# Bias products in place in one ring of four pairs, values three pairs behind scores, two loads at other places

## What was changed

Four edits. `PTr2` goes; `PT2` has four pairs in the same bytes, ScalarE writes the exponential into it and VectorE multiplies it there. ScalarE waits for PV of the pair four earlier (`pv >= i - 7`), and VectorE for the exponential alone. Below unit 98, PV of a pair stands behind S of the pair three later; by unit 100 the distance is as before. The residual of block 1 is loaded at the third `CO` tile of block 0 instead of the fifth `CU` tile; those of other blocks stay. `KL` of the pairs 8 to 11 is issued one pair of heads before its use, not three.

```diff
     if a == 2:
-        add(2 * NU * (pi - 3), "KL")
+        add(2 * NU * (pi - 1), "KL")
...
-            unit = P.add("S", a=a, i=i, H=H, s=s, p=p, blocks=blocks, j=j, hh=hh, bank=bank, use=use, inside=False, two=two,
-                         ptr_free=P.pm.get(i - 4, 0))
+            unit = P.add("S", a=a, i=i, H=H, s=s, p=p, blocks=blocks, j=j, hh=hh, bank=bank, use=use, inside=False, two=two)
...
-        upto = idx - 2 if idx < alone - 2 else idx
+        upto = idx - 4 if idx < alone - 4 else idx - 2 if idx < alone - 2 else idx
...
+        if not B and m == 2:
+            load_resid(P, 1)
...
-        if B < 7 and m == 4:
+        if 0 < B < 7 and m == 4:
             load_resid(P, B + 1)
...
-    PTr2 = [A.take(2048) for _ in range(2)]
-    PTr = [t[:, 512 * h:512 * h + 512] for t in PTr2 for h in range(2)]
-    PT2 = [A.take(2048) for _ in range(2)]
+    PT2 = [A.take(2048) for _ in range(4)]
...
-                if k["ptr_free"]:
-                    ew.wait_ge(S["p_mul"], k["ptr_free"])
+                if i >= 8:
+                    ew.wait_ge(S["pv"], i - 7)
...
-                if i >= 4:
-                    ew.wait_ge(S["pv"], i - 3)
-                o, x, c = (PT2[i // 2 % 2], PTr2[i // 2 % 2], 2) if k["two"] else (PT[i % 4], PTr[i % 4], 1)
+                o, c = (PT2[i // 2 % 4], 2) if k["two"] else (PT[i % 8], 1)
...
-                e.tensor_tensor(out=o, in0=x, in1=y, op=ALU.mult).then_inc(S["p_mul"], 1)
+                e.tensor_tensor(out=o, in0=o, in1=y, op=ALU.mult).then_inc(S["p_mul"], 1)
```

More of the change, by code:

```diff
@@ L1017, in pe @@
                             ew.wait_ge(S["o_cp"], H - 1)
-                pt = PT[i % 4]
+                pt = PT[i % 8]
                 r, n = k["blocks"][0]
@@ L1165, in act @@
                 ew.wait_ge(S["sc"], i + 1)
-                if k["ptr_free"]:
-                    ew.wait_ge(S["p_mul"], k["ptr_free"])
+                if i >= 8:
+                    ew.wait_ge(S["pv"], i - 7)
                 if k["two"]:
-                    e.activation(out=PTr2[i // 2 % 2], in_=ps[:, (b - 1) * 512:(b + 1) * 512], func=AF.Exp).then_inc(S["mb%d" % b], 1)
+                    e.activation(out=PT2[i // 2 % 4], in_=ps[:, (b - 1) * 512:(b + 1) * 512], func=AF.Exp).then_inc(S["mb%d" % b], 1)
                 else:
-                    e.activation(out=PTr[i % 4], in_=bank(b), func=AF.Exp).then_inc(S["mb%d" % b], 1)
+                    e.activation(out=PT[i % 8], in_=bank(b), func=AF.Exp).then_inc(S["mb%d" % b], 1)
             elif kind == "ON":
@@ L1362, in dve @@
                 ew.wait_ge(S["mb%d" % k["bank"]], k["use"] + 1)
-                if i >= 4:
-                    ew.wait_ge(S["pv"], i - 3)
-                o, x, c = (PT2[i // 2 % 2], PTr2[i // 2 % 2], 2) if k["two"] else (PT[i % 4], PTr[i % 4], 1)
+                o, c = (PT2[i // 2 % 4], 2) if k["two"] else (PT[i % 8], 1)
                 if k["p"] == 2:
-                    o, x = [t.rearrange("p (b w q) -> p b w q", b=4 * c, w=2) for t in (o, x)]
+                    o = o.rearrange("p (b w q) -> p b w q", b=4 * c, w=2)
                     y = bass.AP(tab.tensor, tab.offset + 64 * (k["a"] % 2), [list(tab.ap[0]), [0, 4 * c], [128, 2], [1, 64]])
                 else:
-                    o, x = [t.rearrange("p (b q) -> p b q", b=2 * c) for t in (o, x)]
+                    o = o.rearrange("p (b q) -> p b q", b=2 * c)
                     y = bass.AP(tab.tensor, tab.offset, [list(tab.ap[0]), [0, 2 * c], [1, 256]])
-                e.tensor_tensor(out=o, in0=x, in1=y, op=ALU.mult).then_inc(S["p_mul"], 1)
+                e.tensor_tensor(out=o, in0=o, in1=y, op=ALU.mult).then_inc(S["p_mul"], 1)
             elif kind == "ON":
```

## What the kernel has to compute

```
a = rms_norm(x);  u, q, k, v = a @ w_in
A = multiscale pooling of u (windows 2, 4, 8, 16), a linear map per group
for (window, dilation) in ((128, 1), (512, 4), (2048, 16)):     # 8 heads of 64
    scores = rms_norm(q) / 8 . rms_norm(k) + T5 bias(head, distance)
    acc, sum  over keys t - i * dilation, i = 0 .. window / dilation
B = (sum of the three accs) / (sum of the three sums)
h = x + concat(A, B) @ w_out
y = h + relu(rms_norm(h) @ w_up)^2 @ w_down
```

## Where the time went without the edit

| | us |
|---|---|
| median of 3 runs | 1597.94 (1595.95 to 1600.68) |
| the profiled execution | 1603.32 |
| its span, slowest core (5) | 1601.6 |
| the other cores | 1583.8 to 1598.6 |
| TensorE busy | 1535.4 (96%) |
| VectorE, ScalarE, GpSimd busy | 811.1, 735.9, 206.4 |

### Profiler output for the unedited kernel

How to read it: one execution, slowest core, us unless ns; L and a number is a source line. 1 busy time by engine, 2 the same in 40 slices (tenths; PEclk the granted TensorE clock), 3 DMA queues, 4 the chain that set the end, 5 groups by cost and what they waited for, 6 DMA issues and landing times.

```text
span 1601.6 us, 31526 instructions; the slowest of 8 cores (1583.8 to 1601.6 us)
## 1 busy us (share of the span) xinstructions
PE 1535.4 (96%) x10128; PEld 819.2 (51%) x10128; DVE 811.1 (51%) x1248; ACT 735.9 (46%) x1179; POOL 206.4 (13%) x272
## 2 busy tenths in 40 slices
PE   5999999997889899999999999999999999999999
PEld 2444444447745555655555555555555544444444
DVE  3378777775755454555454445444444532333322
ACT  2867966667855443544354335434443421321210
POOL 1436565560010000000000000000000000000000
PEclk9999999998989999999999999999999999999999
DMA  8879989978989888867695667668666665756553
GB/s 185 199 147 148 162 142 147 194 144 216 231 134 234 212 211 229 224 203 191 184 274 157 203 201 211 195 189 257 171 181 182 182 203 184 240 155 188 167 158 116
DMA packets 172892, 302.46 MB, mean 189 GB/s; under 512 B 40064, under 2 KB 73984, under 8 KB 169152
## 3 DMA queue, kind: packets, MB, share of 16 engines
q1 hardware_dynamic: 162416, 268.52, 59.1%
q0 software_dynamic: 9024, 31.62, 14.9%
q10 hardware_dynamic: 1296, 0.31, 0.1%
HBM read 291.59 MB, written 59.27 MB: 219 GB/s over the span
## 4 chain that ended last, share of the span: by engine, by line
PE 86%; DMA 5%; issue 3%; DVE 2%; ACT 2%; SPq 1%; POOL 0%; DVEq 0%; ACTq 0%; POOLq 0%
PE ps L1084 27%; PE ps L1069 27%; PE ps L975 14%; PE ps L1051 7%; PE ps L937 3%; DMA arena<-xT 2%; PE ps L1039 2%; PE ps L1033 1%; PE ps L929 1%; PE ps L1026 1%; DMA ksc<-arena 1%; PE ps L948 1%; PE ps L980 1%; ACT arena L1169 1%; DMA arena<-vsc 1%
## 5 line engine op out<-in xcount | busy, mean ns | idle before, releaser
L1084 PE MATMUL ps<-arena 128*128 128x512 bf16 x2048 | 468.6, 379 | 0.4 <-DVE arena L1400 0.2
L1069 PE MATMUL ps<-arena 128*128 128x512 bf16 x2048 | 466.2, 382 | 0.0
L1069 PEld LDWEIGHTS ps<-arena 128*128 128x128 bf16 x2048 | 199.0, 99 | 220.7 <-issue 7.9
L1084 PEld LDWEIGHTS ps<-arena 128*128 128x128 bf16 x2048 | 197.6, 98 | 216.9 <-issue 1.1
L1412 DVE TENSOR_TENSOR arena<-arena 128x512 bf16<-128x512 f32 x256 | 177.4, 693 | 221.2 <-ACT arena L1212 220.1
L975 PE MATMUL ps<-arena 128*128 128x512 bf16 (+1 forms) x1280 | 285.7, 374 | 2.4 <-DVE arena L1244 2.4
L1212 ACT ACTIVATE arena<-ps 128x512 f32<-128x512 f32 x256 | 152.8, 597 | 277.7 <-PE ps L1069 267.3
L1372 DVE TENSOR_TENSOR arena<-arena 128x512 bf16<-128x512 bf16 (+1 forms) x333 | 154.2, 467 | 223.4 <-ACT arena L1171 184.1
L937 PE MATMUL ps<-arena 128*128 128x64 bf16 (+1 forms) x1536 | 234.6, 212 | 13.8 <-ACT arena L1171 6.3
L1171 ACT ACTIVATE arena<-ps 128x512 bf16<-128x512 f32 x282 | 157.1, 594 | 187.3 <-PE ps L937 181.4
L975 PEld LDWEIGHTS ps<-arena 128*128 128x128 bf16 x1280 | 122.8, 98 | 147.0 <-issue 3.8
(11 more groups left out here) (77 smaller groups left out, 1172.0 us busy)
## 6 DMA issues: line engine op xcount, KB each, us to landing
arena<-wup_bf SPq DMA_DIRECT2D x256, 256.0 KB, 4.1
arena<-wdn_bf SPq DMA_DIRECT2D x256, 256.0 KB, 3.7
arena<-vsc SPq DMA_DIRECT2D x50, 384.0 KB, 7.3
arena<-xT SPq DMA_DIRECT2D x8, 2048.0 KB, 11.6
arena<-wo_bf SPq DMA_DIRECT2D x64, 256.0 KB, 3.3
out<-arena SPq DMA_DIRECT2D x64, 256.0 KB, 2.2
arena<-vsc SPq DMA_DIRECT2D x80, 192.0 KB, 5.3
arena<-xT POOLq DMA_DIRECT2D x22, 512.0 KB, 10.3
```

The source lines that it names most:

```text
L1069: t = e.matmul(bank(k["bank"]), lhsT=wring[k["wt"] % NW][:, j, :], rhs=cT[:, j, :], start=j == 0, stop=j == 7)
L1084: t = e.matmul(bank(k["bank"]), lhsT=wring[k["wt"] % NW][:, j, :], rhs=ffT[:, 8 * q + j, :], start=q + j == 0, stop=q == 3 and j == 7)
```

## On the chip

The kernel now needs 0.56% less time.

| | ratio to before | 95% interval | median, us |
|---|---|---|---|
| the changed kernel | 0.9944 | 0.9931 to 0.9957 | 1588.02 (before beside it: 1596.05) |
| the same, measured again | 0.9941 | 0.9927 to 0.9955 | 1587.32 (before beside it: 1598.16) |

What follows compares the result with a forecast made beforehand. Bound by TensorE's waits for VectorE's products (360 to 440 us) and for late value loads with a lowered clock (480 to 530 us). 2.8 + 7.2 = 10.0 us off the median 1597.9 gives 1588 us, range 1581 to 1597.

Steps and rivals of the forecast that it cites:

- The two places named: Attention without other work, 360 to 440 us, and the full-DMA stretch, 480 to 530 us: everything to win lies there.
- Part 1: Ring of four pairs, values three pairs behind, 360 to 440 us: fewer waits for products, 2.8 us, from 0 to 6.9.
- The long wait: TensorE's 2.24 us wait at 372.25, VectorE standing at memsets: stays, but one more pair of scores before it gives 1.0 us.
- no wait ended by the multiply: Sign for step 1: in 360 to 440 us no TensorE wait ends on the multiply; the stretch is 2 to 3 us shorter.
- The first residual ahead of the third pair's far values: In attention, the 2 MB load now precedes those value loads: nil cost, with some 5 us of cover.
- Part 2: Second residual issued near 448.4 instead of 479.61 us: 3.6 us of its 7.9 us load done before 480.
- queue clears entirely: Rival, 14%: conversions in 450 to 480 us are put off, all 9.9 us leave the full stretch; 15.2 us gained, 1582.7.
- the 20 named: Sign for step 2: the second residual, issued near 446 us, lands in under 20 us.
- Part 3: Kept keys loaded later: the first old place frees 2.0 us between the two stalls; new places cost nothing.
- Sum of parts 2 and 3: In 480 to 530 us: 5.6 us of 8.4 us of waits plus 1.6 us of clock, 7.2 us, bounds 0 and 12.4.
- The backlog that only moves: Rival, 20%: nothing of the residual is absorbed before 480 us; only 3 us gained, 1595.
- the residual that makes its own wait: Rival, 8%: issued at 448.4, it delays the query load past the scores at 487.56; 12 us of stall, 1605.

Runs made afterwards that it cites:

- ring and lag: The kernel before with the ring of four pairs in place and values three pairs behind scores, both loads at their old places: ratio 0.9965.
- the ring kernel: The kernel before with the ring of four pairs in place, values still two pairs behind scores, both loads at their old places: ratio 0.9988.
- three kernels: The kernel before, ring and lag (0.9965) and the ring kernel (0.9988), all with both loads at the old places; 126.1 us in the fourth column.
- the four rows of the table with the ring: Two executions of the changed kernel (0.9944, 0.9941), ring and lag (0.9965) and the ring kernel (0.9988); rest of the span 982.7, 982.7, 982.7, 982.8 us.

## Afterwards

### Why the prediction was right, and where it wasn't

**What bounds the kernel.** The two places named held: 2.1 and 7.5 us of the gain lie in them, 0.5 us elsewhere. The page of before reads 7, 8, 8, 9 and 8 tenths in the five slices from 360 to 560 us, so the second place reaches into the slice behind 520, where the wait at 525.66 lies.

**Part 1, predicted 2.8 us (0 to 6.9), measured 2.1.** The mechanism held in the main: waits for products turn into waits for exponentials (VectorE down by 5.4 us, ScalarE up by 2.4 with ring and lag), and the lag is what gives, not the ring. It is about half of them and not the larger part that was said. The long wait behaved as said: with one pair of scores more in front it went from 2.16 us at 371.79 to 1.39 at 372.07 on core 1, 0.8 us for the 1.0 counted, and the short waits for products are gone there. The argument said nothing of waits for issue and on the value loads of the second pair of heads (3.4 us at 387.22 on core 1); in the means above they are 4.5 us before and 5.8 with the lag, and they may be why 2.1 and not 2.8 us came, though the 0.7 us between is within what single executions differ by. And "no wait ended by the multiply", in the list of what would show it, was stricter than the sum, which itself left 1.2 us of the wait at 372.25. The product in place costs nil: 699 ns for 49 of them, in the ring kernel 700.

The first residual ahead of the third pair's far values cost nothing by itself: no wait on values stands at the third pair's in after. The waits for issue near 405 and 414 stand behind this residual; before had 3.6 us of such waits in the mean as well.

**Part 2, predicted 3.6 us of work absorbed.** This term was undersized. I took 0.12 of 30 us as free, room for 3.6 x 0.267 = 1.0 MB. Lay the 30 us on every core from 7 us behind its own first tile of w_out (450 to 480 on core 5 of before): in the mean of the eight cores the DMA engines go from 149 to 216 GB/s there, 67 x 30 us = 2.0 MB more, nearly the whole load, and the share from 0.77 to 0.95. Two things were wrong with the term. A share is time in which packets are under way, not work: from 450 to 480 in before, the conversions' queue reads 46.1% on core 5 and 26.6% on core 1, at 1.44 and 1.31 MB. And core 5's 0.88 was among the highest: the mean of the eight cores in 450 to 480 is 0.80 before (0.66 to 0.91). The rival "queue clears entirely" named what happens: it is the conversions that are put off. Their landings go from 4.0 to 5.4 us before to 6.5 to 7.3 after, whichever core one takes, and no wait on them shows. By the Trainium skill, DMA: Bandwidth & Descriptors, section on queues, rings and completion order, an engine goes round its queues in turn, a packet at a time; these landings agree with it. The query load took 9.6 to 15.3 us by core (4.5 to 7.5 before), so at least 10 of the 26 us between its issue and its use in before were left. The residual's own landing, 13.6 us on core 1 and 15.0 on core 5, is under the 20 named.

**Part 3, predicted 2.0 us.** Alone the keys gave 3.5 us in the fourth column. The table splits the column's excess over 116.6 us into waits on values and the time that a clock under 1.00 costs (TensorE's busy time times what the granted clock is short of 1.00), in us, mean of eight cores:

| | waits on values | clock | excess of the column |
|---|---|---|---|
| both loads at the old places (three kernels) | 7.2 | 2.0 | 9.5 |
| keys alone moved | 4.2 | 1.4 | 6.0 |
| residual alone moved | 2.9 | 1.1 | 4.5 |
| after (two executions) | 1.4 | 0.3 | 2.0 |

So the keys took 3.0 us of waits where their queue work was counted as 2.0, and 0.6 us of clock. Nothing waits at the new places.

**Sum of parts 2 and 3, predicted 7.2 us, measured 7.5.** By the same table this is 5.8 us of waits and 1.7 us of clock, where 5.6 and 1.6 were forecast. Both terms are nearly the number, with two errors behind them that cancel: more was absorbed than 3.6 us, so that 0.9 us (1.9 in the second execution) of waits was left and not 2.8; and the whole of it was smaller than 12.4 us. The three kernels with the old loads stand 9.5 us above the floor of 116.6, whereas core 5, from which I took 12.4 us, was the slowest. That they cancel is luck. The clock in 500 to 510 and 525 to 535 is 1.00 on core 1 of after.

**Rivals.** The backlog that only moves (1595) and the residual that makes its own wait (1605) are out: no scores wait on a query load near 480. The queue that clears entirely was right in the mechanism; its 1582.7 was not reached because what there was to be had is 9.5 us in the mean of cores, not 12.4, and because 0.9 to 1.9 us of waits stayed. A residual that makes its own wait exists after all, in the kernel with it behind unit 89, by another mechanism than the one I named.

**Not foreseen:** from unit 102 on the prediction counted nil, but the rest of the kernel, from the norm of block 1 on, is 0.5 us shorter in the four rows of the table with the ring. It lies in the blocks that still have attention units between their tiles: from norm to norm of blocks 1 to 5 the kernel takes 150.60, 146.46, 146.87 and 147.13 us for 150.70, 146.58, 146.95 and 147.26 before, while from the norm of block 6 to that of block 7 both take 124.54. Which of the two removed waits it comes from, or whether it does, is not shown. The waits that are left there in after are few (core 1, behind 560 us):

```profile
PE ps L1050 <- DVE arena L1416: 0.7, 1, 0.7
PE ps L936 <- ACT arena L1170: 0.6, 4, 0.2
```

### What to carry to other kernels

A wait of an engine that is itself waited for is worth nothing until the bound engine's own stand is removed: here ScalarE's 9.5 us disappeared with the ring and turned into a wait for TensorE, and the later reading of products gave the gain. When loads are late behind a few large ones, move out each large load that isn't due; but look at what moves while the engines read nearly full (GB/s beside the share), and average the waits over all cores before you take one core's as the prize, and lay windows by a mark in the program, since cores and kernels reach it up to 7 us apart. For each wait removed, ask which wait takes over: here those for exponentials, for value loads, for the mixing rows, and some with no releaser in the profile.

### What the runs showed of the hardware

- A DMA share near full is no measure of how much more can pass: in one execution of before, 140 GB/s read 0.88 on core 5 and 144 GB/s read 0.66 on core 1; on core 5 of after the like 30 us passed 215 GB/s at 0.98, with the 2 MB load in them.
- A 2 MB load issued in the middle of attention goes with waits of TensorE that have no releaser: single ones of up to 2.5 us behind the first residual, 6.23 us when the second was issued at 423.32 us; in sum 4.1 to 5.1 us in the mean of the cores, and 1.0 when the first went to 366 us. What it holds up is open.
- Of 9.5 us that late loads cost between two norms, 7.2 us are the waits themselves and 2.0 us TensorE's clock, granted at 0.98 on the average of that stretch.
- A bf16 product of 128 x 1024 elements written over its own input takes 699 ns, the same as in a buffer of its own; the exponential into the shared ring 1023 ns for 1022. An exponential of half the columns took 596 ns, so not half the time.
